# Feed-forward of two layers: 24 first-matrix panels of each taken in pairs, seven products of quarters in place of eight

**Profiler page.** The page is one execution under the profiler, slowest core; times in us unless marked ns, Lnnn a source line. Parts: engine busy times, 40 slices in busy tenths (PEclk is TensorE's granted clock), DMA queues, the critical chain, the costliest instruction groups (busy, mean ns, idle before and its releaser), DMA issues.

```text
span 2822.4 us, 39533 instructions
## 1 busy us (share of the span) xinstructions
PE 2716.7 (96%) x16362; PEld 2368.1 (84%) x16362; DVE 1282.5 (45%) x2178; ACT 1016.7 (36%) x1630; POOL 283.9 (10%) x357
## 2 busy tenths in 40 slices
PE   8989999999999999999999999999899999999997
PEld 6877899999988888788888988888888887888886
DVE  4444563343523323464344543334666655633323
ACT  4444352223323222352233332323557543522221
POOL 0000210000300000120000310011211121200003
PEclk9999999999999999999999999999999999999998
DMA  4111233222022221323222042222321212232220
GB/s 137 46 38 50 87 98 107 90 90 90 27 71 76 75 82 60 98 82 106 97 96 97 31 155 96 83 95 71 112 88 62 92 51 91 78 109 90 97 68 31
DMA packets 66531, 232.94 MB, mean 83 GB/s; under 512 B 8880, under 2 KB 9264, under 8 KB 65968
## 3 DMA queue, kind: packets, MB, share of 16 engines
q1 hardware_dynamic: 66352, 230.41, 24.4%
HBM read 228.25 MB, written 2.10 MB: 82 GB/s over the span
## 4 chain that ended last, share of the span: by engine, by line
PE 85%; DVE 5%; ACT 4%; POOL 2%; issue 2%; DMA 1%; SPq 0%; DVEq 0%; POOLq 0%; ACTq 0%
PE ps L578 74%; PE ps L886 2%; POOL R L2628 2%; PE ps L1012 1%; PE ps L588 1%; DVE R L1890 1%; PE ps L763 1%; PE ps L724 1%; DVE HT L1884 1%; ACT HT L1236 1%; POOL S L2614 1%; PE ps L873 1%; PE ps L1109 1%; PE ps L598 1%; ACT WH L1206 1%
## 5 line engine op out<-in xcount | busy, mean ns | idle before, releaser
L578 PE MATMUL ps<-XH,WH 128*128 128x264 f32 (+2 forms) x1856 | 540.7, 334 | 15.5 <-DVE XL L2588 7.9
L578 PE MATMUL ps<-XH,LENT 128*128 128x512 f32 (+2 forms) x2096 | 532.3, 343 | 8.1 <-DVE XL L1906 7.9
L578 PE MATMUL ps<-XL,WH 128*128 128x264 f32 (+2 forms) x1856 | 526.2, 326 | 0.0
L578 PE MATMUL ps<-XH,WL 128*128 128x264 f32 (+2 forms) x1856 | 525.0, 325 | 0.0
L578 PE MATMUL ps<-HH,LENT 128*128 128x264 f32 (+2 forms) x2220 | 491.7, 319 | 1.9 <-DVE LENT L1862 1.9
L578 PEld LDWEIGHTS ps<-XH,LENT 128*128 128x128 f32 x2096 | 359.1, 190 | 60.1 <-DVE XL L1906 12.0
L1862 DVE TENSOR_TENSOR WL<-RAW,WH 128x1024 fp32r<-128x1024 f32 (+1 forms) x232 | 285.1, 1229 | 271.6 <-ACT WH L1206 271.4
L578 PEld LDWEIGHTS ps<-HH,LENT 128*128 128x128 f32 x2220 | 362.0, 190 | 31.9 <-DVE LENT L1862 2.3
L578 PEld LDWEIGHTS ps<-XH,WH 128*128 128x128 f32 x1856 | 321.8, 191 | 56.4 <-issue 9.3
L578 PEld LDWEIGHTS ps<-XH,WL 128*128 128x128 f32 x1856 | 321.3, 191 | 28.1
L578 PEld LDWEIGHTS ps<-XL,WH 128*128 128x128 f32 x1856 | 321.5, 191 | 26.6
(11 more groups left out here) (215 smaller groups left out, 2627.8 us busy)
## 6 DMA issues: line engine op xcount, KB each, us to landing
RAW<-in_wf SPq DMA_DIRECT2D x128, 512.0 KB, 3.3
RAW<-in_wr SPq DMA_DIRECT2D x48, 512.0 KB, 3.3
RAW<-in_wg SPq DMA_DIRECT2D x44, 512.0 KB, 3.2
RAW<-in_wu SPq DMA_DIRECT2D x44, 512.0 KB, 3.3
RAW<-in_wd SPq DMA_DIRECT2D x32, 512.0 KB, 3.2
RAW<-in_we SPq DMA_DIRECT2D x24, 512.0 KB, 3.3
RAW<-in_wm SPq DMA_DIRECT2D x24, 512.0 KB, 3.2
RAW<-in_wro SPq DMA_DIRECT2D x16, 512.0 KB, 3.2
```

Source lines behind the costliest of these rows:

```text
L578: mm = e.matmul(o[:, at:at + m], wt, xt[:, k, c0 + a * m:c0 + (a + 1) * m], start=(n == 0 and j == 0), stop=(n == nk - 1 and j == 2))
```

**Old kernel.**

| what | value |
|---|---|
| time, median of 3 runs | 2818.64 us (2817.19 to 2820.15) |
| the profiled execution's own time | 2824.22 us |
| its span | 2822.4 us |
| mean granted TensorE clock | 0.985 of full |
| TensorE matmul busy | 2716.7 us (96%), 16362 matmuls |
| VectorE busy | 1282.5 us (45%) |
| ScalarE busy | 1016.7 us (36%) |
| chain that ended last | TensorE 85%, VectorE 5%, ScalarE 4% |
| costliest line of that chain | the panel matmuls, 74% |
| weight traffic | 512 KB a panel, 3.3 us from issue to landing |

**Computes.**

```python
D_MODEL = 1024; SEQ = 512; N_META = 16; D_FF = 4096      # layer 0 works on 528 tokens, layer 1 on 512

def _sq_relu_mlp(h, w1, w2):
    return jnp.square(jax.nn.relu(h @ w1)) @ w2

h = _layer_norm(DEEPNORM_ALPHA * h + _sq_relu_mlp(h, ffn_w1[layer], ffn_w2[layer]), ...)   # layer 0 and 1
```

**Change tried.** In chunks 1 to 3 of each of the two feed-forwards (24 panels a layer) two panels are taken together as a matrix of 2 x 2 quarters: K halves (4 tiles of 128) by the two panels; the tokens are 2 x 2 quarters too, K halves by token halves. The four quarters of the output are then put together from seven products P1 to P7 in place of eight (the form with 15 additions). P5, P6, P7 and P3 have a sum of weight quarters (S1 to S4) as a factor, made by VectorE for each pair; P5, P6, P7 and P4 have a token sum (in TABR, in two places in LENT, and in a quarter of XH and XL), made once a layer. ScalarE and VectorE split each of the seven weight factors on its own (128 x 512). The products go to PSUM banks that are partly added to in place (P2 on P1, P3 on P5, P4 on P7), and VectorE combines them with U2 and U4. A pair takes four slots, not two, and the token sums take one lent slot in layer 0 and two in layer 1. The square, computed by both engines before, is now made by ScalarE alone for the pairs. The load of one table (DT) comes later.

The diff, cut to its core (the names that the cut parts bring are signals and views):

```diff
+PARTS = ("P1", "P6", "P5", "P2", "P7", "P3", "P4")
+PART_AT = {"P1": (0, 0), "P6": (0, 1), "P5": (1, 0), "P2": (1, 1), "P7": (2, 0), "P3": (2, 1), "P4": (3, 0)}
+SLOT_LAST = ("P6", "P2", "P3", "P4")
+PART_BANK = {"P1": 1, "P2": 1, "P6": 6, "P5": 5, "P3": 5, "P7": 7, "P4": 7}
+PAIRS = {AT["wf1", 32 * layer + 8 * c + j]: ("ln00", "ln10")[layer] for layer in range(2) for c in range(1, 4)
+         for j in range(0, 8, 2)}
+SECOND = {i + 1 for i in PAIRS}
+FIRST_PAIR = {ln: min(i for i in PAIRS if PAIRS[i] == ln) for ln in set(PAIRS.values())}
+LAST_PAIR = {ln: max(i for i in PAIRS if PAIRS[i] == ln) for ln in set(PAIRS.values())}
+PAIR_NO = {i: n for n, i in enumerate(sorted(PAIRS))}
...
+UNITS, UNIT_AT = [], []
+for _i in range(NPLAN):
+    UNIT_AT.append(len(UNITS))
+    if _i not in SECOND:
+        UNITS.extend([(_i, u) for u in range(7)] if _i in PAIRS else [(_i, None)])
+UNIT_AT.append(len(UNITS))
...
+    sums = {"ln00": [("lent", 12352)], "ln10": [("lent", 0), ("lent", 2048)]}
+    shut = {AT["wf1", NLEAD]: "ln00", AT["wf1", 32 + NLEAD]: "ln10"}
+    opened = {AT["wf2", 27]: "ln00", AT["wf2", 59]: "ln10"}
...
+        if i in SECOND:
+            place.append(None)
+            before.append(None)
+        elif i in PAIRS:
+            four = [ring.popleft() for _ in range(4)]
+            ring.extend(four)
+            place.append(four)
+            before.append([had.get(s) for s in four])
+            for q, s in enumerate(four):
+                had[s] = (i, q)
...
+    def place_of(kind, a):
+        if kind == "own":
+            return WH[:, a, :], WL[:, a, :], WL32[:, a, :]
+        return LENT[:, a:a + 1024], LENT[:, a + 1024:a + 2048], SCR[:, a + 1024:a + 2048]
...
+    def part(i, p):
+        q, a = PART_AT[p]
+        return [t[:, 512 * a:512 * a + 512] for t in place_of(*PLACE[i][q])]
+    def quarters(i):
+        return [RAW[:, n % NRAW, 512 * a:512 * a + 512] for n in (i, i + 1) for a in range(2)]
+    PAIR_S2 = HT[:, 0:2, :].rearrange("p a c -> p (a c)")[:, 0:512]
+    def pair_sums(i):
+        a = 3 + 2 * (PAIR_NO[i] % 2)
+        return HT[:, a, :], HT[:, a + 1, :]
...
+    def token_sum(ln, n):
+        c0, T = (0, TW) if ln == "ln00" else (NM, 512)
+        T2 = T // 2
+        if n == 3:
+            return [t[:, 0:4, c0 + T2:c0 + T] for t in (XH, XL, XL32)]
+        if n == 1:
+            place, plain, a = TABR, TAB, 0
+        else:
+            place, plain, a = LENT, SCR, {"ln00": (0, 12736), "ln10": (0, 2048)}[ln][n == 4]
+        return [t[:, b:b + 4 * T2].rearrange("p (k c) -> p k c", k=4)
+                for t, b in ((place, a), (place, a + 4 * T2), (plain, a + 4 * T2))]
...
+    def raw_free(i):
+        if i in PAIRS:
+            return S.w_sum[i, "S4"]
+        if i in SECOND:
+            return S.part_lo[i - 1, "P4"]
+        return S.w_lo[i]
 
...
+        def pair(i, c0, T, freed):
+            ln, T2 = PAIRS[i], T // 2
+            def X_of(k, a):
+                return [x[:, 4 * k:4 * k + 4, c0 + a * T2:c0 + (a + 1) * T2] for x in X]
+            rhs = {"P1": X_of(0, 0), "P2": X_of(1, 0), "P3": X_of(1, 1), "P4": token_sum(ln, 4), "P5": token_sum(ln, 1),
+                   "P6": token_sum(ln, 2), "P7": token_sum(ln, 3)}
+            frees = {"P1": freed, "P6": (S.comb, i, "U2"), "P5": (S.comb, i, "C12"), "P7": (S.comb, i, "C21")}
+            behind = {"P2": S.first[i], "P3": S.comb[i, "U4"], "P4": S.comb[i, "C22"]}
+            for p in PARTS:
+                hi, lo, _ = part(i, p)
+                th, tl = rhs[p][0:2]
+                key = ("part", i, PART_BANK[p])
+                w.wait_ge(*S.part_lo[i, p])
+                if p in ("P4", "P5", "P6", "P7"):
+                    w.wait_ge(*S.t_lo[ln, {"P4": 4, "P5": 1, "P6": 2, "P7": 3}[p]])
+                if p in frees:
+                    o = bank(key, 1, frees[p], keep=True)
+                else:
+                    o = acc(key, 1)
+                    w.wait_ge(*behind[p])
+                for k in range(4):
+                    wh, wl = hi[:, k * 128:(k + 1) * 128], lo[:, k * 128:(k + 1) * 128]
+                    for n, (wt, xt) in enumerate(((wh, th), (wh, tl), (wl, th))):
+                        mm = e.matmul(o[:, 0:T2], wt, xt[:, k, :], start=(p in frees and k == 0 and n == 0),
+                                      stop=(k == 3 and n == 2), skip_group_check=True)
+                mm.then_inc(*S.part(i, p))
+                if p in ("P2", "P6", "P3", "P4"):
+                    give(key)
...
             for c in range(4):
                 for j in range(NLEAD if c == 0 else 0, 8):
                     idx = 32 * layer + 8 * c + j
-                    drain(gemm("wf1", idx, X, x_ready(ln_in, None), c0, T, (S.relu, AT["wf1", idx], None)))
+                    i = AT["wf1", idx]
+                    if i in PAIRS:
+                        pair(i, c0, T, (S.relu, i, "C11"))
+                    elif i not in SECOND:
+                        drain(gemm("wf1", idx, X, x_ready(ln_in, None), c0, T, (S.relu, i, None)))
...
+        def units(self, n, most=99, parts=99):
+            while self.next < n and most and parts and self.can():
+                i, u = UNITS[self.next]
+                self.split(i, u)
                 self.next += 1
-                most -= 1
+                if u is None:
+                    most -= 1
+                else:
+                    parts -= 1
+        def upto(self, n, most=99, parts=99):
+            self.units(UNIT_AT[min(n, NPLAN)], most, parts)
 
         def ahead(self, i):
-            self.upto(i + NMUST)
+            self.upto(i + NMUST, parts=2)
             if not self.quiet:
-                self.upto(i + 10, 2)
+                self.upto(i + 10, 2, 2)
+        def pair(self, i):
+            self.panel = i + 2
+            for n, p in enumerate(PARTS):
+                self.units(UNIT_AT[i] + min(n + 2, 7))
+                assert self.next > UNIT_AT[i] + n
+                if n:
+                    self.upto(i + 10, 1, 1)
+                if p in SLOT_LAST:
+                    self.rel = max(self.rel, order_of((i, SLOT_LAST.index(p))))
+                yield p
 
...
+        def split_part(i, u):
+            p = PARTS[u]
+            A11, A12, A21, A22 = quarters(i)
+            hi, lo, plain = part(i, p)
+            w.wait_ge(*use_done(BEFORE[i][PART_AT[p][0]]))
+            if p in ("P1", "P2", "P4"):
+                w.wait_ge(*S.raw_in[i + (p == "P4")])
+                src = {"P1": A11, "P2": A12, "P4": A22}[p]
+            else:
+                w.wait_ge(*S.w_sum[i, {"P6": "S2", "P5": "S1", "P7": "S3", "P3": "S4"}[p]])
+                src = PAIR_S2 if p == "P6" else plain
+            e.activation(hi, src, ACT.Copy).then_inc(*S.part_hi(i, p))
...
+        def pair_first(i, T2):
+            w.wait_ge(*S.part[i, "P1"])
+            w.wait_ge(*S.r_out[PAIRS[i], 1, 7])
+            if PAIR_NO[i] >= 2:
+                w.wait_ge(*S.comb[sorted(PAIRS)[PAIR_NO[i] - 2], "C21"])
+            e.activation(pair_sums(i)[0][:, 0:T2], acc(("part", i, 1), 1)[:, 0:T2], ACT.Copy).then_inc(*S.first(i))
+        def relu2_pair(idx, c0, T):
+            i, j, T2 = AT["wf1", idx], idx % 8, T // 2
+            stage = f"ff{idx // 32}c{idx % 32 // 8}"
+            def square(j, *ready):
+                t = TMP[:, j % 4, 0:T]
+                for mark in ready:
+                    w.wait_ge(*mark)
+                e.activation(t, t, ACT.Square).then_inc(*S.squared(stage, j))
+                w.wait_ge(*S.squared[stage, j])
+                w.wait_ge(*H_free(stage))
+                to_h(stage, j, None, two(t, T), c0, T)
+            for p in ah.pair(i):
+                if p == "P1":
+                    pair_first(i, T2)
+                elif p == "P2":
+                    w.wait_ge(*S.part[i, p])
+                    tmp(j % 4, S.h_lo, stage, j, None)
+                    e.activation(TMP[:, j % 4, 0:T2], acc(("part", i, 1), 1)[:, 0:T2], ACT.Relu).then_inc(*S.relu(i, "C11"))
+                elif p == "P3":
+                    t = TMP[:, j % 4, T2:T]
+                    w.wait_ge(*S.comb[i, "C12"])
+                    e.activation(t, t, ACT.Relu).then_inc(*S.relu(i, "C12"))
+                    square(j, S.relu[i, "C11"], S.relu[i, "C12"])
+                elif p == "P4":
+                    tmp((j + 1) % 4, S.h_lo, stage, j + 1, None)
+                    t = TMP[:, (j + 1) % 4, 0:T]
+                    w.wait_ge(*S.comb[i, "C22"])
+                    w.wait_ge(*S.comb[i, "C21"])
+                    e.activation(t, t, ACT.Relu).then_inc(*S.relu(i, "C2"))
+                    square(j + 1, S.relu[i, "C2"])
 
         tmp_users = [None] * 4
...
+        def split_part(i, u):
+            A11, A12, A21, A22 = quarters(i)
+            S1, S3, S4 = (part(i, p)[2] for p in ("P5", "P7", "P3"))
+            def lower(p, src):
+                hi, lo, plain = part(i, p)
+                w.wait_ge(*S.part_hi[i, p])
```

(210 more changed lines are left out.)

11 lines of the change are left out of this document (4 added, 7 removed).

**Outcome.** New time over old: 1.0219, so slower.

The changed kernel takes 2881.9 us (median of 4 runs, 2875.76 to 2892.34) where the kernel before took 2819.4 us beside it: ratio 1.0219, 95% interval 1.018 to 1.0257. It is 62.5 us slower, though it has fewer TensorE columns to stream.

The account below looks back on a forecast made before the run. The prediction took TensorE to bound the kernel where the change acts: 30.7 us of matmuls saved less 12 us of TensorE waiting gives 18.7 us saved. Predicted 2800 us, range 2786 to 2815.

Parts of the forecast that it names:

- TensorE bounds the stretch before: Both feed-forwards before the change: TensorE's matmuls busy 45.00 of 45 us at clock 1.00, VectorE 17 to 19, ScalarE 13 to 17.
- The matmuls save 30.7 us: Pairs of panels: fewer or smaller matmuls save 17.5 us in layer 0 and 13.2 us in layer 1, together 30.7 us.
- VectorE needs 11.2 us a pair: VectorE's added work per pair: eleven subtractions 7.6 us, five combinations 2.2 us, two low parts; 11.2 us against TensorE's 10.2.
- TensorE waits 2 us a chunk of four pairs, 12 us in all: Middle pairs of a chunk, VectorE full in turn with ScalarE: TensorE waits 2 us a chunk, 12 us over six chunks.
- the way to a slower kernel: VectorE and ScalarE alternating need 12.5 us a pair and stock ahead does not help: 2846 us; slower by over 0.2%: 0.07.
- The wait that the forecast singled out: In a pair, P4 waits for a combination with only P3's 1.4 us between; part of the 2 us a chunk.
- splitting ahead, up to two pairs: In second-matrix panels VectorE waits 3.38 us of each for TensorE, so it can split up to two pairs ahead.

**Why the prediction was wrong.**

The forecast was 2800 us, 18.7 us faster: 30.7 us of matmuls saved, less 12 us of waiting. The kernel took 2881.9 us, 62.5 us slower. Below, the ring is the circle in which VectorE and ScalarE wait for each other, a combination is VectorE's addition on a product P1 to P7, and a part copy is ScalarE's first half of splitting a weight factor.

**The main cause.** In the changed kernel VectorE and ScalarE work by turns, and the pair lasts as long as the ring of their turns, not as long as the matmuls. In layer 0's first chunk of pairs a pair took 14.55 us against 10.2 us of matmuls, and in the trace it is 14.92 us from one combination of P3 to the next. Each engine takes its instructions in order. VectorE's subtraction for a part of a coming pair, urgent to nobody, stood ahead of the combination of a product that had ended; it waited 2.43 us for a ScalarE copy, and that copy stood behind the relu, square and copy of the current pair. With the combination put first in VectorE's queue, nothing else touched, the kernel took 2824.7 us instead of 2881.9: 57.2 us of the loss were order alone. With ScalarE's part copies issued earlier instead, it took 2840.7 us. (The Trainium skill, "PSUM — Partial Sum Buffer", section "Engine vs sequencer instructions", says that the queues of ScalarE, VectorE and GpSimd are strictly first in, first out; the trace agrees, with a product's combination at 465.05 us behind a subtraction that idled 2.43 us.)

**TensorE bounds the stretch before.** Right: before the change it was busy for 45.00 of 45 us in either layer, at a granted clock of 1.00.

**The matmuls save 30.7 us.** Right: with seven eighths of the matmuls in the same 48 panels and none of the additions, the kernel took 2789.4 us, 30.0 us less than before. The saving exists and the change loses it.

**VectorE needs 11.2 us a pair.** Too much, and the wrong thing to count. The forecast added up the durations of single instructions. Back to back, VectorE's 512-column operations last 0.68 to 0.69 us each but start 0.60 us apart, the next one starts 0.34 us after a combination, and the second weight sum starts 0.83 us after the first, whose result it reads: 11 x 0.60 + 0.23 + 5 x 0.34 + 2 x 0.62 = 9.8 us a pair (an estimate), under TensorE's 10.2. By volume the pair fits. In the kernel after VectorE is busy 25 of 45 us while pairs run late, so the volume does not bound it. (The Trainium skill, "VectorE: DVE Perf Modes", section "The TRN2 errata — SBUF-src ops pay a fixed extra latency per instruction", gives (N+151)/0.96 ns for one float32 tensor_tensor, 691 ns at 512 columns; the trace agrees on the duration, 0.69 us, and the starts 0.60 us apart show that it isn't the pace.)

**TensorE waits 2 us a chunk of four pairs, 12 us in all.** This is the step that failed. Against the kernel with the matmuls alone (2789.4 us) the changed one waits and runs slow for 92.5 us, 15.4 a chunk. The forecast did say that VectorE and ScalarE would alternate, and named as the way to a slower kernel 12.5 us a pair and 2846 us; but it gave it a small chance and priced the alternation by one 0.52 us wait at one split before, where ScalarE's copy had nothing in front of it. In the pair, two such copies stand behind chains of 1.7 to 1.9 us (relu, square, copy), and VectorE idles 2.43 and 2.31 us for them. The wait that the forecast singled out, P4's for the combination of P7, is the smaller one: in layer 0 of the changed kernel it cost TensorE 4.1 us in three waits, while P2's wait for the copy of P1 cost 16.4 us in nine, the longest 3.5 us, and P3's for the combination of P5 8.8 us in six. With the combination first the 16.4 us were 3.3. The forecast also counted on splitting ahead, up to two pairs. It covered the first pair of a chunk and no more: in layer 0's first chunk TensorE's waits were 0.54 us in the first pair, 2.06 in the second, 2.82 in the third and 4.98 in the fourth.

**What else is in the 92.5 us.** 57.2 us go with the order of VectorE's queue. Of the 35.3 that are left, taking 0.9 us a pair from ScalarE (its squares cut to 8 columns) gave 14.5 us, and taking about 1 us a pair from VectorE (two weight sums cut to 8 columns) gave 14.5 as well, each to about 5 us (an estimate from the intervals). Both engines are thus still in series for part of each pair: with the combination first VectorE idles another 1.49 us for a part copy and 0.92 us for the copy of P1. The clock has a part in the 57.2 and in the 35.3 us: in 280 us of layer 0 and 270 us of layer 1 around the pairs its mean was 1.00 and 1.00 before, 0.98 and 0.96 after, 1.00 and 0.97 with the combination first, and 1.00 and 0.99 with seven eighths of the matmuls alone. That is about 0.02 x 280 + 0.04 x 270 = 16 us at most of the loss of the changed kernel (an estimate; where TensorE would have waited anyway a lower clock costs nothing). That it follows from the waits is argued, not shown: no run had the waits without the lower clock.

**What stays open.** The transfers. A pair needs two of three RAW buffers, and the ring closes over one: in its 14.92 us a transfer of 3.1 us runs beside VectorE's last operations and ends 0.55 us after them. In layer 0, the chain that ended last was TensorE alone before the change; from 451 to 722 us of the changed kernel 7.9% of it, 21 us, are transfers, and from 457 to 696 us with the combination first 10.5%, 25 us. The idle time that a transfer ended is less, 3.6 us of VectorE and 7.2 us of ScalarE in layer 0 of the changed kernel. That they are not the main cause is shown by the 57.2 us that came back with the same buffers, and with no less of the chain in transfers. How much of the remaining 35 us is theirs was not tried.

**What to carry to other kernels.**

When a change moves work from a saturated engine to two half-idle ones that feed each other, their busy time says little: write down, for one period, what each has in its queue and what each entry waits for, and look for the ring. Put the operation that others wait for ahead of work for later, on every engine; here that order alone was worth 57.2 us, nearly twice what the matmuls saved. And price a stream of vector operations by the distance between starts, not by duration.

**What the hardware showed that was not expected.**

- Two matmuls of 256 tokens cost hardly more than one of 512: with seven eighths of the matmuls a group of 8 panels in layer 1 fell by 5.03 us, from 50.06 to 45.03, so a panel of 42 matmuls took 5.56 - 5.03 / 8 = 4.93 us, 117.4 ns each, against 5.56 / 48 = 115.9 ns for half of a 512-token matmul.
- Two 5 us windows with 1.85 and 3.07 us of TensorE's waits were followed by windows at a mean granted clock of 0.66 and 0.50, while behind another with 1.88 us it stayed at 1.00. Before the change it was 1.00 in these stretches.
- VectorE's float32 operations of 512 columns last 0.69 us and start 0.60 us apart, so a sum of durations made its work 1.4 us a pair too large.
